# Convolution of a two-layer trunk: from 8 phases and 16 channels to 16 phases and 8 channels per product

**Trace summary.** One profiled execution on the slowest core, in us unless ns is written; L12 is line 12 of the kernel. 1 busy time (PEld: TensorE's weight loads), 2 busy tenths in 40 slices (PEclk: granted clock), 3 DMA queues, 4 the chain that ended last, 5 costly groups with the idle time before them and its releaser, 6 DMA issues.

```text
span 2753.2 us, 36679 instructions; the slowest of 8 cores (2736.6 to 2753.2 us)
## 1 busy us (share of the span) xinstructions
PE 2643.1 (96%) x12448; PEld 1220.8 (44%) x12448; DVE 1365.6 (50%) x2044; ACT 876.5 (32%) x1405; POOL 458.0 (17%) x382
## 2 busy tenths in 40 slices
PE   6899999999988999999999999999999899999998
PEld 2344444444444444444445444444444444444443
DVE  3574444643447533564455653464443664446444
ACT  4273212311437311332244621232123652123113
POOL 2302001310240200321120110040011020013001
PEclk9778999999999999999999999999999999999999
DMA  9375464755737655677566646485546564638551
GB/s 223 102 160 127 66 88 99 133 79 75 137 104 177 126 73 80 119 143 130 81 149 188 169 62 92 63 187 77 77 92 161 105 166 71 90 68 164 78 77 62
DMA packets 252307, 310.90 MB, mean 113 GB/s; under 512 B 5728, under 2 KB 204512, under 8 KB 249952
## 3 DMA queue, kind: packets, MB, share of 16 engines
q0 software_dynamic: 168624, 168.44, 42.7%
q1 hardware_dynamic: 83504, 140.12, 16.0%
HBM read 415.89 MB, written 61.08 MB: 173 GB/s over the span
## 4 chain that ended last, share of the span: by engine, by line
PE 82%; DVE 7%; ACT 5%; issue 4%; DMA 1%; POOL 1%; SPq 0%; DVEq 0%; ACTq 0%; POOLq 0%
PE ps L369 31%; PE ps L359 29%; PE ps L280 7%; PE ps L348 6%; PE ps L325 4%; DVE H L501 2%; PE ps L297 2%; PE ps L318 1%; DVE VF L631 1%; ACT GP L870 1%; POOL SQN L1047 1%; DVE VF L589 1%; PE ps L265 1%; DVE ST L576 1%; ACT RT L898 1%
## 5 line engine op out<-in xcount | busy, mean ns | idle before, releaser
L359 PE MATMUL ps<-H,W 128*128 128x512 bf16 x4096 | 901.5, 380 | 8.2 <-DVE H L501 7.9
L369 PE MATMUL ps<-VF,W 128*128 128x512 bf16 x4096 | 893.8, 379 | 2.8 <-DVE VF L631 2.8
L898 ACT ACTIVATE RT<-ps 128x512 f32<-128x512 f32 x512 | 303.9, 597 | 1150.4 <-PE ps L359 1116.2
L359 PEld LDWEIGHTS ps<-H,W 128*128 128x128 bf16 x4096 | 401.0, 98 | 499.5 <-issue 31.4
L369 PEld LDWEIGHTS ps<-VF,W 128*128 128x128 bf16 x4096 | 400.3, 98 | 489.2 <-issue 10.3
L642 DVE TENSOR_TENSOR X<-ps,X 128x512 f32<-128x512 f32 x512 | 354.0, 691 | 492.6 <-PE ps L369 491.1
L631 DVE TENSOR_TENSOR VF<-ps,RT 128x512 bf16<-128x512 f32 x512 | 351.8, 690 | 476.2 <-ACT RT L898 475.8
L1031 POOL DMA_DIRECT2D W<-w_ff x128 | 112.9, 882 | 1574.1 <-PE ps L359 617.5
L802 ACT ACTIVATE SQN<-X 128x512 f32<-128x512 f32 (+1 forms) x320 | 194.5, 626 | 313.8 <-DVE X L642 117.8
L1047 POOL TENSOR_TENSOR SQN<-SQN 128x512 f32<-128x512 f32 (+1 forms) x180 | 240.6, 1336 | 292.4 <-ACT SQN L802 277.2
L280 PE MATMUL ps<-H,W 128*128 128x512 bf16 x1024 | 249.5, 402 | 12.2 <-DVE H L501 10.9
(11 more groups left out here) (74 smaller groups left out, 1157.4 us busy)
## 6 DMA issues: line engine op xcount, KB each, us to landing
W<-w_ff POOLq DMA_DIRECT2D x128, 1024.0 KB, 10.5
X<-xT SPq DMA_DIRECT2D x24, 1024.0 KB, 14.9
W<-w_out POOLq DMA_DIRECT2D x16, 1024.0 KB, 12.7
xsd<-X SPq DMA_DIRECT2D x16, 1024.0 KB, 6.3
X<-xsd SPq DMA_DIRECT2D x16, 1024.0 KB, 14.8
outT<-X SPq DMA_DIRECT2D x16, 1024.0 KB, 12.2
W<-w_in POOLq DMA_DIRECT2D x14, 1024.0 KB, 11.7
tapd<-X SPq DMA_DIRECT2D x8, 1280.0 KB, 8.1
```

The source lines that it names most:

```text
L359: ins = mm(bank(b), lhsT=W[:, slot(r), dc, (hc % 4) * 128:(hc % 4 + 1) * 128], rhs=H[:, dc, tsl(t)], start=(dc == 0), stop=(dc == 7))
L369: ins = mm(bank(b), lhsT=W[:, slot(r), hc, (dco % 4) * 128:(dco % 4 + 1) * 128], rhs=Fb[:, t % 2, hc, :], start=(hc == 0), stop=(hc == 7))
L898: activation(out=RT[:, r % 4, :], in_=bank(place["ps_ff1", s, q, t, hc]), func=AF.Relu).then_inc(*up("relu", s, q, t, hc))
```

**Starting point.**

| what | value |
| --- | --- |
| timed runs, lowest, median and highest | 2740.57, 3209.53, 3213.34 us |
| profiled execution, its own time | 2754.46 us |
| its span, slowest core (all: 2736.6 to 2753.2) | 2753.2 us |
| TensorE (PE) busy | 2643.1 us (96%), 12448 matmuls |
| VectorE (DVE) busy | 1365.6 us (50%) |
| ScalarE (ACT) busy | 876.5 us (32%) |
| GpSimd (POOL) busy | 458.0 us (17%) |
| convolution matmuls (L297), of all | 640, busy 79.3 us |
| chain that ended last | PE 82%, DVE 7%, ACT 5%, issue 4% |

**Reference program.**

```python
h = rms_norm(x, norm1_g[l])
proj = jnp.einsum('bsd,dc->bsc', h, w_in[l])          # u_a, v_a, val_b, gate_b: 512 columns each
a_out = spatial_gating(u_a, v_a, ...)                 # gelu, LayerNorm, 128x128 position mix
g = val_b * jax.nn.sigmoid(gate_b)
c = lax.conv_general_dilated(g, conv_w[:, None, :], window_strides=(1,), padding=[(30, 0)],
                             feature_group_count=512) + conv_b   # causal depthwise, width 31
b_out = silu(layer_norm(c.reshape(bsz, seq, 4, 128), ...))       # per group of 128 channels
x = x + jnp.einsum('bsc,cd->bsd', jnp.concatenate([a_out, b_out], -1), w_out[l])
x = x + jnp.square(relu(rms_norm(x, norm2_g[l]) @ w_ff1[l])) @ w_ff2[l]
```

**Change tried.** The number of phases goes from 8 to 16 and of channels in a product from 16 to 8. A group of 128 channels now takes 16 blocks of 3 shifts at 128 columns. The per-block operations (leaving PSUM, SiLU) come in 16 pieces of 128 columns instead of 8 of 256; the layout of positions, the row length of the transfers to and from HBM (now 128 columns of bf16) and the parameter tables follow. The tap table in SBUF holds one layer at a time, and the second layer's is loaded after the first layer's four groups are built. The mean and the column sums get tiles of their own (CSB, MEAN).

```diff
-PH = 8
-CH = 16
+PH = 16
+CH = 8
 GA = 128 // CH
 NM = TP // PH
+NB = 512 // NM
+CL = 128 // PH
+NCG = 1024 // CH
 NQ = (KW - 1 + PH - 1) // PH + 1
 HALO = NQ - 1
...
-NTAP = 64 * NS
+NTAP = NCG // 2 * NS
+NTO = GA * NQ * 128
...
-    TAPS = sb("TAPS", [128, 64, NS], BF16)
+    TAPS = sb("TAPS", [128, NCG // 2, NS], BF16)
+    CSB = sb("CSB", [128, 2, NM], BF16)
+    MEAN = sb("MEAN", [128, 2, NM], F32)
...
-        return ap.rearrange("p (j n c) -> p n j c", j=PH, c=16)[:, 4 * t:4 * t + 4, :, :]
+        return ap.rearrange("p (j n c) -> p n j c", j=PH, c=CL)[:, 4 * t:4 * t + 4, :, :]
...
-    taps_of = lambda s, gi: xflat16(tslot(s, gi))[:, 0:5120]
-    csq_of = lambda s, gi: xflat16(tslot(s, gi))[:, 5120:7168]
-    cs_of = lambda s, gi: xflat16(tslot(s, gi))[:, 7168:7424]
-    mean_of = lambda s, gi: xflat(tslot(s, gi))[:, 3712:3968]
+    taps_of = lambda s, gi: xflat16(tslot(s, gi))[:, 0:NTO]
+    csq_of = lambda s, gi: xflat16(tslot(s, gi))[:, NTO:NTO + 2048]
+    cs_of = lambda s, gi: CSB[:, gi % 2, :]
+    mean_of = lambda s, gi: MEAN[:, gi % 2, :]
...
         def conv(s, gi):
             for k in range(4):
-                take(("ps_conv", s, gi, k), ("cev", s, gi, 2 * k + 1), 4 + k)
+                take(("ps_conv", s, gi, k), ("cev", s, gi, NB * k + NB - 1), 4 + k)
...
-                    pe.wait_ge(*at("tap_dve" if (s, gi) == (0, 0) else "tap_pool", s, gi, a // 4))
+                    pe.wait_ge(*at("tap_dve" if (s, gi) == (0, 0) else "tap_pool", s, gi, a // (GA // 2)))
...
-                o = bank(4 + a // 2)[:, (a % 2) * NM:(a % 2 + 1) * NM]
+                o = bank(4 + a // NB)[:, (a % NB) * NM:(a % NB + 1) * NM]
...
             for a in range(GA):
                 i = ((s % 2) * 4 + gi) * GA + a
-                vec.scalar_tensor_tensor(out=cc(gi)[:, a * NM:(a + 1) * NM], in0=bank(4 + a // 2)[:, (a % 2) * NM:(a % 2 + 1) * NM],
+                vec.scalar_tensor_tensor(out=cc(gi)[:, a * NM:(a + 1) * NM], in0=bank(4 + a // NB)[:, (a % NB) * NM:(a % NB + 1) * NM],
                                          scalar=CBC[:, i:i + 1], in1=mean_of(s, gi), op0=ALU.add, op1=ALU.add
...
     def emit_taps(engine, s, gi, k):
-        lg = ((s % 2) * 4 + gi) * GA
+        n, h = GA // 2, NTO // 2
         return engine.tensor_tensor(
-            out=taps_of(s, gi)[:, k * 2560:(k + 1) * 2560].rearrange("p (q c j) -> p q c j", c=CH, j=PH),
+            out=taps_of(s, gi)[:, k * h:(k + 1) * h].rearrange("p (q c j) -> p q c j", c=CH, j=PH),
...
+                if s == 0 and r == 5:
+                    for k in range(2):
+                        pool.wait_ge(*at("tap_pool", 0, 3, k))
+                        pool.wait_ge(*at("tap_dve", 0, 0, k))
+                    gp.dma_start(out=TAPS[:].rearrange("p a s -> p (a s)"), in_=tp_d[:, NTAP:2 * NTAP]
+                                 ).then_inc(*up("taps", 1, by=16))
...
```

More of the change, by code:

```diff
@@ L32 @@
 NS = NQ * PH
-O_G1, O_G2, O_GF, O_SLG, O_SLB, O_CB, O_CG, O_CBE = 0, 16, 32, 40, 48, 56, 120, 184
-NPV = 248
+O_G1, O_G2, O_GF, O_SLG, O_SLB, O_CB, O_CG, O_CBE = 0, 16, 32, 40, 48, 56, 56 + NCG, 56 + 2 * NCG
+NPV = 56 + 3 * NCG
 T_WS, T_BIAS = 0, 1024
 NPT = 2048
-NTAP = 64 * NS
+NTAP = NCG // 2 * NS
+NTO = GA * NQ * 128
 class Events:
@@ L85, in build_pass @@
     pt_d = nc.dram_tensor("pt", [128, NPT], F32, kind="ExternalInput").ap()
-    tp_d = nc.dram_tensor("tp", [128, NTAP], F32, kind="ExternalInput").ap()
+    tp_d = nc.dram_tensor("tp", [128, 2 * NTAP], F32, kind="ExternalInput").ap()
     outT = nc.dram_tensor("outT", [D, T], F32, kind="ExternalOutput").ap()
     xsd = nc.dram_tensor("xsd", [D, TP], F32, kind="Internal").ap()
-    tapd = nc.dram_tensor("tapd", [8, 128, 5120], BF16, kind="Internal").ap()
+    tapd = nc.dram_tensor("tapd", [8, 128, NTO], BF16, kind="Internal").ap()
     wmd = nc.dram_tensor("wmd", [128, 1024], BF16, kind="Internal").ap()
@@ L114, in build_pass @@
     CBS = sb("CBS", [128, 8], F32)
-    CBC = sb("CBC", [128, 64], F32)
+    CBC = sb("CBC", [128, NCG], F32)
     ST = sb("ST", [128, 16, 6], F32)
@@ L611, in tap_build @@
                 dve.wait_ge(*at("h", "n1", 0, 1, 7))
-            dve.wait_ge(*at("taps"))
+            dve.wait_ge(*at("taps", s % 2))
             dve.wait_ge(*at("mask"))
@@ L665, in vector_program @@
                                       ).then_inc(*up("const", "njf"))
-                    vec.tensor_reduce(out=CBS[:], in_=PV[:, O_CB:O_CB + 64].rearrange("p (g a) -> p g a", a=GA), op=ALU.add,
+                    vec.tensor_reduce(out=CBS[:], in_=PV[:, O_CB:O_CB + NCG].rearrange("p (g a) -> p g a", a=GA), op=ALU.add,
                                       axis=AX.X).then_inc(*up("const", "cbs"))
@@ L681, in vector_program @@
                 vec.tensor_tensor(out=CBC[:].rearrange("p (g a) -> p g a", a=GA),
-                                  in0=PV[:, O_CB:O_CB + 64].rearrange("p (g a) -> p g a", a=GA),
+                                  in0=PV[:, O_CB:O_CB + NCG].rearrange("p (g a) -> p g a", a=GA),
                                   in1=bank(place["ps_cb",])[:, 0:8].unsqueeze(2).to_broadcast([128, 8, GA]), op=ALU.add
@@ L1001, in emit_taps @@
     def emit_taps(engine, s, gi, k):
-        lg = ((s % 2) * 4 + gi) * GA
+        n, h = GA // 2, NTO // 2
         return engine.tensor_tensor(
-            out=taps_of(s, gi)[:, k * 2560:(k + 1) * 2560].rearrange("p (q c j) -> p q c j", c=CH, j=PH),
-            in0=TAPS[:, lg + 4 * k:lg + 4 * k + 4, :].rearrange("p a (q j) -> p (a q) j", j=PH).unsqueeze(2).to_broadcast([128, 20, CH, PH]),
-            in1=MASK[:].unsqueeze(1).unsqueeze(3).to_broadcast([128, 20, CH, PH]), op=ALU.mult)
+            out=taps_of(s, gi)[:, k * h:(k + 1) * h].rearrange("p (q c j) -> p q c j", c=CH, j=PH),
+            in0=TAPS[:, gi * GA + n * k:gi * GA + n * k + n, :].rearrange("p a (q j) -> p (a q) j", j=PH).unsqueeze(2).to_broadcast([128, n * NQ, CH, PH]),
+            in1=MASK[:].unsqueeze(1).unsqueeze(3).to_broadcast([128, n * NQ, CH, PH]), op=ALU.mult)
     def gpsimd_program():
@@ L1060, in tap_build @@
                 pool.wait_ge(*at("h", "n1", 1, (1, 3)[gi], 7))
-            pool.wait_ge(*at("taps"))
+            pool.wait_ge(*at("taps", s % 2))
             pool.wait_ge(*at("mask"))
@@ L1074, in gpsimd_program @@
         pool.wait_ge(*at("xl1_7"))
-        gp.dma_start(out=TAPS[:].rearrange("p a s -> p (a s)"), in_=tp_d).then_inc(*up("taps", by=16))
+        gp.dma_start(out=TAPS[:].rearrange("p a s -> p (a s)"), in_=tp_d[:, 0:NTAP]).then_inc(*up("taps", 0, by=16))
         gp.memset(ONESJ[:], 0.0).then_inc(*up("onesj", 0))
@@ L1088, in gpsimd_program @@
         ws = PT[:, T_WS:T_WS + 1024].rearrange("p (a j m) -> p a j m", a=8, j=PH)
-        gp.affine_select(out=WMN.rearrange("p (a j m) -> p a j m", a=8, j=PH), in_=ws, pattern=[[0, 8], [1, PH], [PH, 16]],
+        gp.affine_select(out=WMN.rearrange("p (a j m) -> p a j m", a=8, j=PH), in_=ws, pattern=[[0, 8], [1, PH], [PH, CL]],
                          compare_op=ALU.is_ge, fill=0.0, base=0, channel_multiplier=-1).then_inc(*up("wmn"))
@@ L1231, in sync_program @@
         for j in range(PH):
-            dma(out=WM[16 * j:16 * j + 16].rearrange("p a t -> p (a t)"), in_=wmd.rearrange("(m j) c -> j m c", j=PH)[j]
+            dma(out=WM[CL * j:CL * j + CL].rearrange("p a t -> p (a t)"), in_=wmd.rearrange("(m j) c -> j m c", j=PH)[j]
                 ).then_inc(*up("wm", by=16))
@@ L1313, in per_channel @@
     def per_channel(a):
[L1314 to L1317, removed]
+        return np.repeat(f(a).reshape(NCG, CH).T, PH, axis=0)
+    pv[:, O_CB:O_CB + NCG] = per_channel(inp["conv_b"])
+    pv[:, O_CG:O_CG + NCG] = per_channel(inp["conv_ln_g"])
+    pv[:, O_CBE:O_CBE + NCG] = per_channel(inp["conv_ln_b"])
     def position(a):
-        return np.ascontiguousarray(a.reshape(a.shape[:-1] + (16, PH)).swapaxes(-1, -2)).reshape(a.shape)
+        return np.ascontiguousarray(a.reshape(a.shape[:-1] + (CL, PH)).swapaxes(-1, -2)).reshape(a.shape)
     pt = np.zeros((128, NPT), np.float32)
@@ L1324, in prep_shared @@
     pt[:, T_BIAS:T_BIAS + 1024] = np.broadcast_to(position(f(inp["sgu_b"]).reshape(8, 128)).reshape(1, 1024), (128, 1024))
-    cw = f(inp["conv_w"]).reshape(2, KW, 32, CH)
-    tp = np.zeros((CH, PH, 64, NS), np.float32)
+    cw = f(inp["conv_w"]).reshape(2, KW, NCG // 2, CH)
+    tp = np.zeros((CH, PH, NCG, NS), np.float32)
     for j in range(PH):
-        tp[:, j, :, j:j + KW] = cw[:, ::-1].transpose(3, 0, 2, 1).reshape(CH, 64, KW)
+        tp[:, j, :, j:j + KW] = cw[:, ::-1].transpose(3, 0, 2, 1).reshape(CH, NCG, KW)
     return {
@@ L1335, in prep_shared @@
         "pt": pt,
-        "tp": tp.reshape(128, NTAP),
+        "tp": tp.reshape(128, 2 * NTAP),
     }
@@ L1352 @@
         m = dict(shared)
-        m["xT"] = np.ascontiguousarray(x[b].reshape(T // 128, 16, PH, D).transpose(3, 0, 2, 1).reshape(D, T))
+        m["xT"] = np.ascontiguousarray(x[b].reshape(T // 128, CL, PH, D).transpose(3, 0, 2, 1).reshape(D, T))
```

(2 more changed lines are left out.)

**Forecast.** TensorE bounds the untouched feed-forward part; the mixing chain runs largely over ScalarE and VectorE. Net 2 to 4 us a step, 8 to 16 in all, partly taken in by idle time, on 2740.6 us: 2749 us, range 2715 to 2785.

**Effect.** Run time went up by 1.3%.

The changed kernel took 2786.38 us (median of five runs, 2780.6 to 2935.74), the kernel before 2879.98 us in the same session (2740.57 to 3213.34). The two medians can't be set against each other, because in some executions of either kernel the cores of one die ran at a lower granted clock and took longer; comparisons here leave such executions out, and where a mean core time is given, it is the mean over the cores of all dies that were granted a clock of 0.978 or more throughout. The ratio of the two kernels is 1.0127, with a 95% interval of 1.0102 to 1.0152: the change costs 1.27%, which is 35 us of 2742 us.

The account below looks back on a forecast made before the run.

Parts of the forecast that it names:

- SiLU in 16 pieces: ScalarE in the mixing stages: a group takes 6.5 us instead of 4.1, 2.4 us more, on two to three groups a step.
- exit from PSUM in 16 pieces: Leaving PSUM in the mixing stages: from 3.2 to about 4.8 us, 1.6 us more, crossed once a step by the chain.
- matmuls, statistics and all else: Savings on a step's chain: 3.4 us from its first two convolutions, about 1 us from smaller statistics operations.
- how many SiLUs the chain crosses: Mixing stage: the chain of a step crosses about two to three SiLUs, each 2.4 us longer.
- TensorE's 15 us of idle time: Four mixing stages of some 154 us, TensorE busy for 139: the idle time takes in part of the added 8 to 16 us.
- The price of a piece: SiLU on ScalarE: 0.51 us at 256 columns, about 0.10 us less at 128, so 0.41 us each.
- The matmuls' saving: Convolutions on TensorE: 48 matmuls in about 2.7 us instead of 40 in 4.5, 1.7 us less each, 27 us for sixteen.
- surely shorten the chain: First two convolutions of each step, on the chain as matmuls: 3.4 us less.
- The rival for slower: HBM to convolution layout: doubled transfers of 4.9 us, two a step, add 39 us, above 2796 us; slower by over 2%: 0.09.
- The other rival: Mixing stages: TensorE alone sets the stage, all 27 us are gained, 2714 us; faster by over 2%: 0.05.

**Why the prediction was off.**

The forecast was 2749 us, 2715 to 2785 us, practically no change. The kernel lost 35 us (1.27%, 1.02 to 1.52%) and its median, 2786.38 us, stands just past the upper end.

**The main cause is SiLU in 16 pieces instead of 8 on ScalarE.** Its busy time rose from 64.7 to 100.0 us, 35.3 us over sixteen groups, 2.2 us each. With SiLU alone put back to 8 pieces (the odd blocks' gains and biases left out), the rest of the change kept, the kernel took 1.0003 times the time before (0.9988 to 1.0018). With nothing but that cut made in the old kernel, it took 2787.43 us in one execution, against 2744.07 us.

The terms of the forecast for one step, and what they measured by mean core times (kernels with SiLU, with the exit from PSUM, and with both put back to 8 pieces; 2737.7 us is the kernel before):

| term, us a step | forecast | measured |
| --- | --- | --- |
| SiLU in 16 pieces | +4.8 to +7.2 | +9.9 (2768.9 less 2729.3 us, over four steps) |
| exit from PSUM in 16 pieces | +1.6 | +1.1 (2733.6 less 2729.3 us) |
| matmuls, statistics and all else | -4.4 | -2.1 (2729.3 less 2737.7 us) |
| sum | +2 to +4, in part taken in by idle time | +8.9 |

**The step that failed: how many SiLUs the chain crosses.** The prediction counted "about two to three" a step, and let TensorE's 15 us of idle time in the stage take in part of the sum. All four count: with groups 2 and 3 put back alone the ratio was 1.0053, with groups 0 and 1 alone 1.0052, each pair about 20 us, more than the 18 us by which two SiLUs in each of four steps grew. The four need 8.8 us more a step, 35 us over four steps. The count was read rightly from the step that the forecast looked at, where the old chain of waits holds 22 of 32 SiLU pieces. But a chain tells what was last to finish before the change, and this one moved. On core 6 it held 31.0 us of SiLU before (22, 23, 16 and 8 pieces of 32 in the four steps) and 82.9 us after (64, 63, 62 and 40 pieces of 64). ScalarE runs in program order, and its SiLUs stand ahead of the gelu of v and u that free TensorE's banks. For the late pair the slack was already used up: TensorE waited 0.34 us there before and 3.97 us after. The idle time did not absorb anything, as it was not spare: of the 12.8 us that TensorE waited in the second step's stage of core 6 before, VectorE released 9.8 us and ScalarE 3.0 us, both links of this very sequence.

**The price of a piece was right.** Forecast were 0.41 us a piece and 2.4 us more a group; measured are 100.0/256 = 0.39 us and 2.2 us. The Trainium skill (ScalarE: Activation LUTs, section What ACT_TABLE_LOAD costs) gives 186 ns and 0.833 ns an element for one ACTIVATE, and 93 ns more for each operand that is a [128,1] pointer. With gain and bias both such pointers its figures make an estimate of 479 ns at 128 columns and 585 ns at 256; the trace agrees, with 480 and 588 ns.

**The exit from PSUM was rightly counted once a step, at too high a price.** Forecast were 1.6 us a group; busy time rose by 1.0 us a group, from 51.5 to 67.5 us in all. The forecast took VectorE's saving for 128 columns fewer from a slope measured on ScalarE, 0.10 us a piece, and it was 0.13 us (474 to 340 ns). With SiLU and the exit both put back the mean core time was 2729.3 us, with SiLU alone 2733.6 us, so the exit cost 4.3 us, one a step. With the exit put back and SiLU left in 16 pieces the kernel took 2785.08 us in one execution, beside the changed one's 2780.6 to 2786.38 us, which is too coarse to show this.

**The matmuls' saving was right in size, but only a part of it arrived.** A convolution was to take 1.7 us less (by the forecast's own rows, 4.54 less 2.73 us, it is 1.8). It took 2.86 us, 1.7 us less, and the sixteen fell from 79.3 to 54.6 us, 24.7 us, where 27 us were forecast. Of 3.4 us a step that "surely shorten the chain", and 1 us from smaller statistics, half arrived: with SiLU and the exit put back the kernel was 8.4 us faster than before, 2.1 us a step. This is the second reason for the miss, some 9 us. On core 6, with SiLU put back, the second step's mixing stage (from its first convolution to the output projection) took 113.17 us with TensorE busy for 96.84; in the kernel before it took 116.12 us with TensorE busy for 104.44. Of 7.6 us less busy time (a part of it by a higher granted clock, 0.97 against 0.94) 3 us were gained there, and idle time took the rest, 11.7 to 16.3 us: TensorE now waited for VectorE, ScalarE and one load instead. Windows of that core, of the kernel before:

```profile
768.88:885.00 116.12, 104.44 (x597) 57.01 (x598) 77.20 (x128) 68.24 (x106) 22.62 (x7) 0.94 0.60 160
```

and of the changed kernel with SiLU in 8 pieces:

```profile
773.08:886.25 113.17, 96.84 (x661) 51.77 (x662) 81.96 (x160) 67.03 (x106) 24.20 (x7) 0.97 0.66 154
```

The first step gave back what the others gained: with SiLU put back it started its output projection 4.2 us later than before on core 6 (224.89 against 220.72 us). Its first convolution began 3.8 us later (111.13 against 107.34 us), and ahead of its last one TensorE waited for the load into the convolution layout, where it had not waited before (TensorE in order of time):

```profile
174.51 4.44 PE L303 MATMUL ps<-GP,X 128*128 128x128 bf16 x48 [6.78 <-DMA GP<-spd]
```

This one load landed 27.2 to 28.5 us after its issue on the eight cores, against 10.6 to 15.1 us before. It was issued at 146.52 us, in the same two microseconds as the second layer's tap table and two weight tiles on GpSimd's queue (146.25 to 147.74 us). Before, those weights were issued at 136.16 and 137.09 us, ahead of it; on GpSimd they stand behind the tap builds, which now took 5.7 us instead of 4.8 us each. Whether that meeting, the shorter rows or the larger tap build on VectorE (12.5 us instead of 10.8 us) costs the first step its gain was not tried, so that part stays open.

**The rival for slower, transfers in rows of 256 bytes, was wrong as it was priced.** It doubled 4.9 us for each transfer. At the median the load into the convolution layout took 4.4 us (4.9 before) and the store out of it 5.0 us (4.5 before). The Trainium skill (DMA: Bandwidth & Descriptors, section Specifications) puts the smallest transfer at line rate at 512 bytes. The packets agree in direction, 18 ns for one of 256 bytes against 27 ns for one of 512 (medians on core 6), a third more a byte; the median landing of the transfers shows no such toll, and there the measurement decides. No run put the old rows back alone, so their own part of the time is not shown. The other rival, that TensorE alone sets the stage and 2714 us result, failed with the idle time.

**The granted clock was left out.** After the wait of 3.97 us TensorE ran at a granted clock of 0.51, the 1.2 GHz level, for some 3 us, and the matmuls of u took 15.55 us instead of 13.97 us. Over the four steps of core 6 these matmuls lost 6.2 us; with SiLU put back they took 13.97 us in each. With the 35.3 us of busy time that makes 41.5 us, near the 39.6 us that SiLU in 16 pieces cost.

**What to carry to other kernels.**

A smaller tile is charged on every engine that walks over the tiles: count the pieces on each of them, not only the matmuls, and take the fixed part of a piece from two shapes of the same engine in the trace. Where an engine's work stands in program order ahead of what frees the bottleneck's buffers, charge every one of its operations in that stage, even if the engine is busy for only a third of the time: the chain of waits before the change named 69 of 128 pieces here, and 229 of 256 after it. The idle time of the bottleneck in such a stage is the sign of that sequence and not a cushion. Where the pieces differ only by a gain and a bias, it is worth asking first whether those can be applied elsewhere, so that the work needs no cut; this was not tried here.

**What the runs showed of the hardware.**

Matmuls of 128 columns, each with new weights, followed each other in 2.86/48 = 0.060 us, against 0.11 us for those of 256 columns, so halving the columns nearly halved the time from one to the next. A SiLU piece took 480 ns at 128 columns and 588 ns at 256. Halving the row length of a 512 KB transfer from 512 to 256 bytes changed its median time to landing by half a microsecond at most, in either direction, while its packets took 18 instead of 27 ns each, at twice the number. The same load took 27.2 to 28.5 us where it was issued together with three larger ones. A TensorE stretch of 5 us with 1.03 us of work in it was followed by some 3 us at the 1.2 GHz level. Waits of 3.06, 3.97 and 4.91 us were followed by 1.6 to 2.9 us of lost time in the next 64 matmuls, and another wait of 3.06 us by none.
